# Pairing the score tiles of differential attention and dividing its row sums between VectorE and GpSimd

**Trace summary.** How to read it: one execution, slowest core, us unless ns; L and a number is a source line. 1 busy time by engine, 2 the same in 40 slices (tenths; PEclk the granted TensorE clock), 3 DMA queues, 4 the chain that set the end, 5 groups by cost and what they waited for, 6 DMA issues and landing times. The chain is left out here.

```text
span 18864.2 us, 250105 instructions; the slowest of 8 cores (18584.3 to 18864.2 us)
## 1 busy us (share of the span) xinstructions
PE 13007.0 (69%) x63841; PEld 5817.2 (31%) x63841; DVE 10289.4 (55%) x17369; ACT 7682.2 (41%) x14331; POOL 2211.0 (12%) x1897
## 2 busy tenths in 40 slices
PE   5665555676766767667777777777776335777787
PEld 4322213444444444432222222222221112333333
DVE  1444332333333333339999999999998213344443
ACT  1222222111211111128888888888886002222222
POOL 1111101223132222310000000000000221000000
PEclk9777655555555555559999999899898666777777
DMA  3121111101101010010000000000000331000000
GB/s 105 66 73 67 52 43 40 22 18 20 22 17 25 14 24 18 17 27 4 4 13 4 4 5 12 4 5 12 4 4 18 109 113 58 27 19 21 25 19 23
DMA packets 391697, 554.22 MB, mean 29 GB/s; under 512 B 138736, under 2 KB 286736, under 8 KB 389980
## 3 DMA queue, kind: packets, MB, share of 16 engines
q1 hardware_dynamic: 320224, 286.10, 5.6%
q0 software_dynamic: 70080, 252.11, 4.3%
HBM read 336.22 MB, written 201.90 MB: 29 GB/s over the span
## 5 line engine op out<-in xcount | busy, mean ns | idle before, releaser
L945 ACT ACTIVATE t_apT<-p_apsS 128x512 bf16<-128x512 f32 x8448 | 4877.6, 598 | 814.7 <-DVE t_aacc L952 507.5
L952 DVE TENSOR_TENSOR t_aacc<-t_aacc,t_apT 128x512 f32<-128x512 f32 x8320 | 5078.1, 690 | 0.6 <-ACT t_apT L945 0.5
L946 PE MATMUL p_apsO<-t_apT,t_aVV 128*128 128x512 bf16 x8448 | 3335.7, 405 | 1370.0 <-ACT t_apT L945 1297.3
L946 PEld LDWEIGHTS p_apsO<-t_apT,t_aVV 128*128 128x128 bf16 x8448 | 800.5, 97 | 3499.5 <-issue 3495.1
L719 PE MATMUL p_hps<-t_d,t_zin 64*128 64x260 bf16 x3072 | 1130.9, 375 | 1053.1 <-DVE t_Ys L727 423.8
L903 PE MATMUL p_apsS<-t_aQT,t_aKT 64*128 64x512 bf16 x8448 | 1725.0, 405 | 63.9 <-DMA t_aQT<-qT 63.9
L727 DVE CAST t_Ys<-p_hps 128x260 bf16<-128x260 f32 x1536 | 658.9, 429 | 2010.7 <-ACT t_Ys L725 1016.2
L732 PE MATMUL p_hps<-t_Ys,t_gt 128*128 128x64 bf16 x6240 | 1542.4, 303 | 156.7 <-DVE t_ctmp L759 83.5
L734 PE MATMUL p_hps<-t_Ys,t_gt 128*128 128x64 bf16 x6240 | 1547.8, 304 | 0.0
L725 ACT CAST t_Ys<-p_hps 128x260 bf16<-128x260 f32 x1536 | 577.7, 376 | 2183.2 <-DVE t_Ys L727 1094.7
L719 PEld LDWEIGHTS p_hps<-t_d,t_zin 64*128 64x128 bf16 x3072 | 301.8, 101 | 1873.9 <-issue 1873.9
(11 more groups left out here) (207 smaller groups left out, 15620.7 us busy)
## 6 DMA issues: line engine op xcount, KB each, us to landing
t_gA<-uT SPq DMA_DIRECT2D x32, 1024.0 KB
uT<-t_ust SPq DMA_DIRECT2D x96, 256.0 KB
uT<-t_ust POOLq DMA_DIRECT2D x96, 256.0 KB, 2.3
t_xt<-x POOLq DMA_DIRECT2D x32, 512.0 KB, 3.9
t_xt<-x SPq DMA_DIRECT2D x32, 512.0 KB
hk<-t_fhst SPq DMA_DIRECT2D x128, 128.0 KB
hk<-t_fhst POOLq DMA_DIRECT2D x128, 128.0 KB, 2.0
t_zin<-hk POOLq DMA_DIRECT2D x32, 512.0 KB, 8.3
```

Source lines behind the costliest of these rows:

```text
L945: P.op("act", lambda e, ps=ps, pT=pT: e.activation(out=pT[:], in_=ps[:], func=AF.Exp, scale=0.125), reads=[r_ps], writes=[r_pT])
L946: P.op("pe", lambda e, pT=pT, m=m: e.matmul(psO[m][:], vv_t[:, kt, :], pT[:], start=(kt == 0), stop=(kt == NKT - 1)), reads=[r_vv, r_pT], ...
L952: P.op("dve", lambda e, ac=ac, pT=pT: e.tensor_tensor(out=ac[:], in0=ac[:], in1=pT[:], op=ALU.add), reads=[r_pT, r_ac], writes=[r_ac])
```

**Starting point.**

| what | value |
|---|---|
| time before, median (lowest to highest of 2) | 18862.65 us (18862.51 to 18862.79) |
| the profiled execution's own time / span of its slowest core | 18865.74 us / 18864.2 us |
| first and last start of a row-sum addition (L952) | 8412.8 us and 14516.3 us |
| busy from 9500 to 11000 us: DVE / ACT / PE / POOL | 1459.19 / 1261.16 / 1149.67 / 32.60 us |
| granted TensorE clock from 9500 to 11000 us | 0.93 |
| whole span: PE / DVE / ACT / POOL busy | 69% / 55% / 41% / 12% |

**Task.**

```python
def diff_maps(q, k, v, lam):
    s = jnp.einsum("bhmqd,bhmkd->bhmqk", q, k, preferred_element_type=F32) * (DIFF_DH ** -0.5)
    a = jax.nn.softmax(s, axis=-1)
    w = a[:, :, 0] - lam * a[:, :, 1]
    return jnp.einsum("bhqk,bhkd->bhqd", w.astype(v.dtype), v)

def diff_out(o, subln_g, lam_init):
    o = rmsnorm(o, subln_g) * (1.0 - lam_init)
    B, H, L, VD = o.shape
    return o.transpose(0, 2, 1, 3).reshape(B, L, H * VD)
```

**Change tried.** A step's two score tiles become the halves of one tile of 128x2x512 (2 such tiles of two banks instead of 4 of one), and so do its exponentials (4 instead of 6 single ones). Readers and writers of a pair are tracked as those of one buffer: both exponentials are now issued before both value products. The row sums of both maps are added by one instruction 1024 elements wide; VectorE does it in the steps with kt % 3 of 0 and 1, GpSimd, into a second accumulator, in those with kt % 3 of 2. The denominators' matmul adds both accumulators, by four matmuls for a chunk instead of two.

```diff
-    pTs = Rot(P, "apT", [128, 512], BF16, 6)
-    psS = Rot(P, "apsS", [128, 512], F32, 4, psum=True)
+    pTs = Rot(P, "apT", [128, 2, 512], BF16, 4)
+    psS = Rot(P, "apsS", [128, 2, 512], F32, 2, psum=True)
...
-    accs = [Rot(P, f"aacc{m}", [128, 512], F32, 2) for m in range(2)]
+    accs = Rot(P, "aacc", [128, 2, 512], F32, 2)
+    accp = Rot(P, "aaccp", [128, 2, 512], F32, 2)
...
+        ps, r_ps = psS.next()
+        sbank[si] = (ps, r_ps)
         for m in range(2):
             ms = slice(m * 64, (m + 1) * 64)
-            ps, r_ps = psS.next()
-            sbank[(si, m)] = (ps, r_ps)
-            P.op("pe", lambda e, ps=ps, ms=ms: e.matmul(ps[:], kt_t[ms, kt * 128:(kt + 1) * 128], q_t[ms, :], start=True, stop=True),
+            P.op("pe", lambda e, ps=ps, ms=ms, m=m: e.matmul(ps[:, m, :], kt_t[ms, kt * 128:(kt + 1) * 128], q_t[ms, :], start=True, stop=True),
                  reads=[r_kt, r_q], writes=[r_ps])
...
-            P.op("pe", lambda e, px=px, m=m: e.matmul(px[:], ones_1[:], ac[m][0][:], start=True, stop=True),
-                 reads=[r_c, ac[m][1]], writes=[r_px])
+            P.op("pe", lambda e, px=px, m=m: e.matmul(px[:], ones_1[:], ac[0][0][:, m, :], start=True, stop=False),
+                 reads=[r_c, ac[0][1]], writes=[r_px])
+            P.op("pe", lambda e, px=px, m=m: e.matmul(px[:], ones_1[:], ac[1][0][:, m, :], start=False, stop=True),
+                 reads=[r_c, ac[1][1]], writes=[r_px])
...
+            cur_acc[0] = accs.next(); cur_acc[1] = accp.next()
+        ps, r_ps = sbank.pop(si)
+        pT, r_pT = pTs.next()
         for m in range(2):
-            ps, r_ps = sbank.pop((si, m))
-            pT, r_pT = pTs.next()
-            P.op("act", lambda e, ps=ps, pT=pT: e.activation(out=pT[:], in_=ps[:], func=AF.Exp, scale=0.125), reads=[r_ps], writes=[r_pT])
-            P.op("pe", lambda e, pT=pT, m=m: e.matmul(psO[m][:], vv_t[:, kt, :], pT[:], start=(kt == 0), stop=(kt == NKT - 1)),
+            P.op("act", lambda e, m=m: e.activation(out=pT[:, m, :], in_=ps[:, m, :], func=AF.Exp, scale=0.125), reads=[r_ps], writes=[r_pT])
+        for m in range(2):
+            P.op("pe", lambda e, m=m: e.matmul(psO[m][:], vv_t[:, kt, :], pT[:, m, :], start=(kt == 0), stop=(kt == NKT - 1)),
                  reads=[r_vv, r_pT], writes=[r_O[m]])
-            ac, r_ac = cur_acc[m]
-            if kt == 0:
-                P.op("dve", lambda e, ac=ac, pT=pT: e.tensor_copy(ac[:], pT[:]), reads=[r_pT], writes=[r_ac])
-            else:
-                P.op("dve", lambda e, ac=ac, pT=pT: e.tensor_tensor(out=ac[:], in0=ac[:], in1=pT[:], op=ALU.add), reads=[r_pT, r_ac], writes=[r_ac])
+        which = 1 if (kt % 3 == 2) else 0
+        eng = "pool" if which else "dve"
+        first = (kt == 2) if which else (kt == 0)
+        ac, r_ac = cur_acc[which]
+        if first:
+            P.op(eng, lambda e: e.tensor_copy(ac[:], pT[:]), reads=[r_pT], writes=[r_ac])
+        else:
+            P.op(eng, lambda e: e.tensor_tensor(out=ac[:], in0=ac[:], in1=pT[:], op=ALU.add), reads=[r_pT, r_ac], writes=[r_ac])
```

More of the change, by code:

```diff
@@ L940, in issue_rest @@
         if kt == 0:
-            cur_acc[0] = accs[0].next(); cur_acc[1] = accs[1].next()
+            cur_acc[0] = accs.next(); cur_acc[1] = accp.next()
+        ps, r_ps = sbank.pop(si)
+        pT, r_pT = pTs.next()
         for m in range(2):
-            ps, r_ps = sbank.pop((si, m))
-            pT, r_pT = pTs.next()
-            P.op("act", lambda e, ps=ps, pT=pT: e.activation(out=pT[:], in_=ps[:], func=AF.Exp, scale=0.125), reads=[r_ps], writes=[r_pT])
-            P.op("pe", lambda e, pT=pT, m=m: e.matmul(psO[m][:], vv_t[:, kt, :], pT[:], start=(kt == 0), stop=(kt == NKT - 1)),
+            P.op("act", lambda e, m=m: e.activation(out=pT[:, m, :], in_=ps[:, m, :], func=AF.Exp, scale=0.125), reads=[r_ps], writes=[r_pT])
+        for m in range(2):
+            P.op("pe", lambda e, m=m: e.matmul(psO[m][:], vv_t[:, kt, :], pT[:, m, :], start=(kt == 0), stop=(kt == NKT - 1)),
                  reads=[r_vv, r_pT], writes=[r_O[m]])
-            ac, r_ac = cur_acc[m]
-            if kt == 0:
-                P.op("dve", lambda e, ac=ac, pT=pT: e.tensor_copy(ac[:], pT[:]), reads=[r_pT], writes=[r_ac])
-            else:
-                P.op("dve", lambda e, ac=ac, pT=pT: e.tensor_tensor(out=ac[:], in0=ac[:], in1=pT[:], op=ALU.add), reads=[r_pT, r_ac], writes=[r_ac])
+        which = 1 if (kt % 3 == 2) else 0
[6 more added lines that the diff above has]
+            P.op(eng, lambda e: e.tensor_tensor(out=ac[:], in0=ac[:], in1=pT[:], op=ALU.add), reads=[r_pT, r_ac], writes=[r_ac])
         if kt == NKT - 1:
@@ L958, in issue_rest, with d1 @@
                 orw.append((ot, r_ot))
-            ac = [cur_acc[0], cur_acc[1]]
-            def d1(h=h, qc=qc, ac=ac, orw=orw, si=si):
-                args = epilogue1(h, qc, ac, orw)
+            ac2 = [cur_acc[0], cur_acc[1]]
+            def d1(h=h, qc=qc, ac2=ac2, orw=orw, si=si):
+                args = epilogue1(h, qc, ac2, orw)
                 deferred.append((si + 8, lambda: epilogue2(h, qc, *args)))
```

**After the run.** The edit cost 6.4% of the run time.

The changed kernel takes 20046.01 us (median of 11 runs, 19879.33 to 20097.49) against 18850.12 us for the kernel before in the same comparison: ratio 1.0637, 95% interval 1.0599 to 1.0675. The attention stage, from the first to the last start of VectorE's row-sum additions, went from 6104 us (8412.8 to 14516.3) to 7319 us (8443.2 to 15762.3), that is by 1216 us: the whole loss lies there (the time grew by 1196 us). A chunk now takes 114.4 us instead of 95.4.

What follows compares the result with a forecast made beforehand. VectorE, held up by GpSimd's additions, was taken to bound the attention stage: 66 x 1.38 + 15 = 106 us a chunk, less 2, is 104, 550 us more in all; 19,410 us expected, between 18,930 and 20,020.

Steps and rivals of the forecast that it cites:

- the pair's coarser waits: Attention steps: exponentials of step i+2 wait for both of step i, then value products and scores; 1.23 us a step.
- The time of three steps: Attention stage: two VectorE pair additions plus time held up by GpSimd's, 4.1 us, or 1.38 us a step.
- the hold: Attention steps: GpSimd's 2.4 us pair addition keeps VectorE from its own some 1.7 us in each three steps.
- the loss at the square: Kernel before: beside GpSimd's 1.22 us square, an addition released its tile after 1.44 us, not 0.61; 0.83 us lost.
- The rest of the chunk: Chunk time outside the 66 steps: the epilogue, whose waits (reciprocals, square, table loads) remain, 15 us.
- GpSimd's work in VectorE's waits: Each chunk: GpSimd works while VectorE waits anyway, taking some 2 us off 106 us.
- The loop between ScalarE and TensorE: Paired steps: exponentials, value products, scores and signal, 1.3 + 1.16 us for two steps, 1.23 a step, no better than before.
- The strongest way to the other side: Attention steps: GpSimd and VectorE overlap freely, ScalarE bounds at 1.16 us a step, about 18,620 us; over 2% faster, chance 0.04.

**Why the prediction was right in its cause and too low in its size.**

The main cause of the loss: a VectorE addition with both inputs in SBUF and a GpSimd addition hardly run at the same time. Beside GpSimd's, VectorE's 1.23 us addition lasts 2.96 us. Leaving GpSimd's additions out, and nothing else, brings the longest VectorE addition from 3.53 to 1.88 us and the attention stage from 7319 to 6440 us; keeping them all and putting VectorE's running sum into PSUM, so that one input is left in SBUF, brings the longest to 1.233 us. The Trainium skill (SBUF — State Buffer, "Who interferes with whom") says that an instruction of VectorE with two SBUF inputs contends with a GpSimd instruction that reads SBUF, over ports that one of the two holds alone, while one with at most one SBUF input, outside the modes that use both ports, does not contend; for these additions both halves agree with the runs (2.96 us and at most 1.233 us).

- *Direction and mechanism.* The prediction forecast a slowdown with chance 0.63 for over 2%, because the trace before showed one addition losing 0.83 us beside GpSimd's square, and called this larger than the pair's coarser waits. Both held: of the 1216 us that the stage grew, 880 us go when GpSimd's additions are left out and 336 us stay with the pair's loop and epilogue. The parts depend on the order, though: the split alone, on single tiles, lengthened the stage by 1268 us (ratio 1.0741), pairing alone, with every addition on VectorE, by 449 us (1.0294), and the two together by 1216 us, less than the split alone.
- *The time of three steps was put too low; this is the first step that failed.* It was the hold, 1.7 us as twice the loss at the square, beside VectorE's own 2 x 1.22 us: 4.1 us in all and 1.38 us a step. Measured: 4.40 us, 1.465 a step. The hold came out as forecast, 1.73 us (2.96 instead of 1.23). What was too low is VectorE's own part: a pair addition starts 1.33 us after the one before on the same accumulator, so that two take 2.66 us and not 2.44. But that wait is no separate cost: with the addition in two independent halves, 0.60 us apart, the hold grew to 1.93 us, three steps took 4.33 us, and the ratio was 1.0635, the same. So it was luck that the loss of one isolated collision, doubled, gave the pair's hold; on single tiles a collision cost 0.96 us and not 0.83. What carries over is the sum of the two engines' times: by itself GpSimd's pair addition takes 2.12 us and VectorE needs 2 x 1.22 us in the three steps, together 4.56, of which 4.40 and 4.33 were measured. This term is worth 66 x 0.085 = 5.6 us a chunk.
- *The rest of the chunk was taken as unchanged; this is the second.* It was put at 15 us, less 2 us for GpSimd's work in VectorE's waits, and measured at 17.7, 4.7 above that. There are four matmuls with ones instead of two, from two accumulators: ScalarE's wait for its next scores behind them has a median of 3.71 us, where it was 1.78 us before and still is with pairing alone. That is 1.9 us. Another 1.7 us is a path that the prediction left out: GpSimd also issues loads of the next head's keys and values, they now stand behind its additions, and at the three changes of head ScalarE has nothing to do for 111 us in all, against 3 us before; without GpSimd's additions it is 5 us. By subtraction the last 1.1 us is what did not come back of the 2 us. The two terms make 10.3 us a chunk, 660 us for 64 chunks: the difference between the 550 us forecast and the 1216 us that the stage grew. The time, 20046 us, lies 26 us above the range's upper end, and by these estimates it would have lain inside without any one of these parts.
- *The loop between ScalarE and TensorE* was put at 1.23 us a step and measured at 1.26 with GpSimd's additions left out. So the pairing had no gain to give even without the collision: before, VectorE's two single additions took 1.22 us a step.
- *The strongest way to the other side,* free overlap with ScalarE bounding the steps at 1.16 us, fell on both conditions. The engines did not overlap. With VectorE's sum in PSUM they do, and the steps still take 1.26 us: a step's scores stand behind the value products of two steps back, which wait for both of that step's exponentials (TensorE was idle 1518 us of 5000 in front of value products, waiting for ScalarE).

**What to carry to other kernels.**

Work moved from VectorE to GpSimd is a relief only if the two can run side by side: look for one place in the trace where both already work on SBUF, and if VectorE's instruction is stretched there, add the two engines' times instead of taking the longer one (here 4.56 us by the sum, 4.40 measured). An operand in PSUM lifted the collision here, and that is to be weighed against the banks and the copies it needs. See also what else the helping engine issues: loads that stand behind its new work start later. Before a bounding engine is relieved, find how close the next bound is, and whether grouping tiles lengthens the loop behind it: here VectorE needed 1.22 us a step and ScalarE 1.16, and the grouped loop took 1.26.

**What the hardware showed that was not expected.**

- The blocking goes both ways, and the loser's time is in its duration, not in a wait: GpSimd's pair addition has a median of 2969 ns in the changed kernel and 2123 ns where nothing collides, with its idle time put down to other things. Even the 1.22 us square on which the prediction rested was stretched; it lasts 1.04 us with VectorE's sum in PSUM (47.8 us for 46).
- VectorE's addition is hardly slower with its running sum in PSUM (median 1233 ns against 1225), but the first copy of a chunk is: 1228 ns into PSUM, a median of 694 into SBUF where GpSimd adds nothing.
- That first copy has only one SBUF input and is stretched all the same where a GpSimd addition still runs: with the split alone, on single tiles, it takes 410 to 428 ns by itself and up to 1297 ns beside one. So one SBUF input is no safe sign by itself; the additions with one were never stretched.
